# Sparse attention in a decoder layer: a copy of each closed compressed accumulator by ScalarE, and five probability tiles instead of six

## The chip, the cores and the metric

The kernel runs on all 8 cores of one Trainium2 chip. The batch holds 16 sequences; each core computes two of them from beginning to end, with no exchange between cores. The metric is the device time in microseconds of the slowest core.

## What is computed

One post-norm decoder layer: an input projection, two token mixers beside each other, gates, an output projection, layer norm, a SwiGLU feed-forward layer and a second layer norm. The change touches mixer A alone, the sparse attention (8 heads of 64 in 2 groups of 4, 2048 positions). Cut to what matters, for one head:

```python
# compressed branch: 127 compressed blocks (k_cmp, v_cmp)
p     = softmax(mask(q @ k_cmp.T / 8))          # (S, 127)
o_cmp = p @ v_cmp
p_slc = p @ overlap                             # (S, 32) importance of 32 blocks, summed over the group's 4 heads
idx   = top_k(forced(p_slc), 8)                 # 8 blocks of 64 keys per query and group
# selected branch: the same keys for the 4 heads of a group
o_slc = softmax(mask(q_rot @ k_s[idx].T / 8)) @ v_s[idx]
# window branch: the last 512 keys
o_win = softmax(mask(q_rot @ k_w.T / 8)) @ v_w
y_a   = g0 * o_cmp + g1 * o_slc + g2 * o_win
```

## The kernel before

Each sequence goes through six stages: projection for mixer A (np), sparse attention (na), differential attention (da), merge, output projection and feed-forward. An explicit barrier (`end_stage`) closes np and na on every engine. The change lies in stage na, of which there are two, one per sequence.

**Steps.** `nsa_steps` (L227) writes out by hand an order of 248 steps. A unit is a group and a block of 512 queries (Q = 0 to 3), so there are 8 units; in each, four heads follow one another. A step handles at most 1024 columns of scores, in one or two PSUM banks, of the window and selected branches. Compressed steps (`cmp_step`) are sprinkled between those of the unit before the one that they belong to: 32 per sequence, 4 for each unit, every second or third step (steps 0 to 3, then 7, 9, 11, 13; 25, 28, 31, 34; 53, 56, 59, 62; 89, 92, 95, 98; 131, 133, 135, 137; 149, 152, 155, 158; 177, 180, 183, 186). They have one bank of scores (512 columns). With the steps run matmuls of the next stage as filling (`fill`), 2 or 3 per step.

**PE** (`pe_na`, L856). In turn n it issues the scores of step n (`scores`, L877), then the transposes of step n-3 (`turns`), then the value matmuls of step n-3 (`values`, L901, and L898 for the compressed ones), then filling. Scores go in turn to three banks, 0 to 2, so a part of a step waits for the exponential three parts back (`nexp`).

**ACT** (`act_na`, L970). For each part of each step it waits for the scores (`nqk`) and writes exp(0.125 x) from PSUM to `PT[n % NPT]` (L977), a tile of 1024 bf16 columns. Before the first part it waits until the value matmuls of step n - NPT have read that tile (`npv`). When a filling tile is complete it copies it out of PSUM too (`dp_copy`, L1167 to L1180).

**POOL** masks some of the PT tiles (L1003, L1007, L1011) and so stands between the exponential and the value matmuls of a masked step.

**PSUM bank 6** holds, one after another, three kinds of thing: the accumulators of a compressed step (4 blocks of 97 fp32 columns: 64 values, 32 block importances, 1 sum), the transposed selection mask (`selT`) and the transposed output (`yT`). `sixth(signal, point)` (L905) makes PE wait, before it writes the bank, for the signal of the bank's last reader; for a compressed step that is `cev`, given by the multiplication that reads the accumulator last (L1055).

**DVE** (`dve_na`, L1016) closes the branches of a head in the order of the steps. `close_cmp` (L1043) is 4 to 6 short operations that depend on each other: the floor of the sum (L1047), its reciprocal (L1036), times the gate (L1038), the importances times the reciprocal (L1053, where Q > 0), the values times the scale into `ysum` (L1055, `cev`), and the sum over heads (L1058). After a group's fourth head `choose` (L1062 to L1077) finds the eighth-largest importance and writes the mask `nsel`; PE transposes it (L919), `masks` (L1079) copies it into the query tiles (L1084), and the next unit's scores (`unit_starts`) wait for that. `close_win` and `close_sel` (L1086 to L1104) read banks 5 and 4 and give those free (`wev`, `sev`); with the latter the head's output `ybf` is ready, which PE transposes (L929) and `keep_y` keeps (L1109). Eight filling tiles per sequence, done around steps 78 to 113, also need a rotary turn on DVE (L645 to L649).

```python
def sixth(signal, point):
    if readers:
        pe.wait_ge(*at(*readers[-1]))
    readers.append((signal, point))
```

Of the kernel before, what the change touches and what calls it, by code (L numbers as in the profile page):

```python
# [9 lines left out]
F32 = mybir.dt.float32  # L10
# [89 lines left out]
def make_consts():  # L100
# [60 lines left out]
SHARED = {  # L161
    "npp": "proj projV cmp1 cmp2", "nap": "nqk npv selT yT",
    "dpp": "dproj", "dap": "dqk dpv dyT gate", "mgp": "gm0 gm1 bra brb", "wop": "wo hpose",
    "ffp": "ffg ffu dn", "npa": "un_a gt xh sgm",
    "daa": "dexp gth yb", "dap_p": "dmask dsa dsd gfix", "lnp": "lnr lng_p", "mga": "sg0 sg1", "woa": "hbf h1T lnsq lnx",
    "npv": "un_v nrot hb x2 gT", "nav": "nsm cev wev sev nsel maskv ybf ya",
    "dpa": "dun_a", "dpv": "dun_v drot", "dav": "dsm dfree dss dy", "mgv": "mt0 mt1 mtd", "lnv": "zt lnstat lnh z2 AT",
# [46 lines left out]
UNITS = [(kind, j, tg) for kind, j in [("r", 0), ("r", 1), ("c", 0), ("c", 1)] + [("q", j) for j in range(4)]  # L214
         + [("k", 0), ("k", 1)] for tg in range(4)]
FREED = {"r": ("un_v",), "q": ("un_v",), "c": ("un_v", "un_a"), "k": ("un_v", "un_a")}
NPT = 6


def head_before(k1):  # L220
# [153 lines left out]
def emit(nc, es, known):  # L374
    M = Marks(nc, es, known)
    tick, land, at = M.tick, M.land, M.at
# [9 lines left out]
    def place(reg, name, shape, dt):  # L386
        n = 4 if dt == F32 else 2
        for d_ in shape[1:]:
            n *= d_
        off = (where[reg][0] + 63) // 64 * 64  # L390
        assert off + n <= where[reg][1], (name, off + n - where[reg][1])
        where[reg][0] = off + n
        return nc.alloc_sbuf_tensor_at(name, shape, dt, offset=off, align_bytes=64).ap()
# [3 lines left out]
    def pb(i):  # L397
        return ps[:, i, :]
# [73 lines left out]
    PT = [place("na1", f"PT{i}", [128, 1024], BF16) for i in range(NPT)]  # L472
    ysum = [place("na1", f"ysum{i}", [128, 4, 4, 64], F32) for i in range(2)]
    ytmp = place("na1", "ytmp", [128, 4, 64], F32)
    ybf = [place("na1", f"ybf{i}", [128, 4, 128], BF16) for i in range(2)]
    d4 = [place("na1", f"d4{i}", [128, 4], F32) for i in range(2)]
    r4 = [place("na1", f"r4{i}", [128, 4], F32) for i in range(2)]
# [378 lines left out]
    def pe_na(s):  # L856
# [25 lines left out]
        def values(n):  # L882
            st = steps[n]
            if st["masked"]:
                pe.wait_ge(*at("nmask", (s, n)))
            else:
                pe.wait_ge(*at("nexp", (s, n, len(parts[n]) - 1)))
            for kind, g, Q, hh, kb, c0, c1, off, mask, opens, closes in st["segs"]:
                k1 = (s, g, Q, hh)
                if kind == "cmp":  # L890
                    sixth("cev", k1)
                elif opens and k1 != (s, 0, 0, 0):
                    pe.wait_ge(*at({"win": "wev", "sel": "sev"}[kind], head_before(k1)))
                for c in range(c0, c1, 128):
                    qb = c // 128
                    p_ = PT[n % NPT][:, off + c - c0:off + c - c0 + 128]
                    if kind == "cmp":
                        mm = pe.matmul(pb(6)[:, 97 * qb:97 * qb + 97], lhsT=p_, rhs=VC[g][:, 0:97], start=True, stop=True)  # L898
                    else:
                        acc, v0 = (5, 2) if kind == "win" else (4, 0)  # L900
                        mm = pe.matmul(pb(acc)[:, 65 * qb:65 * qb + 65], lhsT=p_, rhs=VSW[:, kb, v0 + g, 0:65],  # L901
                                       start=opens and c == c0, stop=closes and c + 128 == c1, skip_group_check=True)
            mm.then_inc(*tick("npv", (s, n)))
# [65 lines left out]

    def act_na(s):  # L970
        steps = nsa_steps(s)
        for n, st in enumerate(steps):
            for i, (bank, w) in enumerate(nsa_parts(steps)[n]):
                act.wait_ge(*at("nqk", (s, n, i)))
                if n >= NPT and i == 0:
                    act.wait_ge(*at("npv", (s, n - NPT)))
                act.activation(out=PT[n % NPT][:, 512 * i:512 * i + w], in_=pb(bank)[:, 0:w], func=AF.Exp,  # L977
                               scale=0.125).then_inc(*tick("nexp", (s, n, i)))
            if st["fill"] and st["fill"][2] == 8:
                dp_copy(s, st["fill"][0])  # L980
        end_stage(act, "act", s, "na")
# [34 lines left out]
    def dve_na(s):  # L1016
# [26 lines left out]
        def close_cmp(k1):  # L1043
            s_, g, Q, hh = k1
            i = next(turn) % 2
            acc = pb(6)[:, 0:388].rearrange("p (q e) -> p q e", e=97)
            dve.tensor_scalar(out=d4[i][:], in0=acc[:, :, 96], scalar1=1e-30, scalar2=None, op0=ALU.max).then_inc(  # L1047
                *tick("nsm", (k1, "d")))
            dve.wait_ge(*at("nsm", (k1, "d")))
            sc = scale_of(k1, 0, d4[i][:], i)  # L1050
            if Q:
                to = pri if hh == 0 else pn
                dve.tensor_tensor(out=to[:], in0=acc[:, :, 64:96], in1=r4[i][:].unsqueeze(2).broadcast_to([128, 4, 32]),  # L1053
                                  op=ALU.mult).then_inc(*tick("nsm", (k1, "p")))
            dve.tensor_tensor(out=ysum[Q % 2][:, hh], in0=acc[:, :, 0:64], in1=sc, op=ALU.mult).then_inc(*tick("cev", k1))  # L1055
            if Q and hh:
                dve.wait_ge(*at("nsm", (k1, "p")))
                dve.tensor_tensor(out=pri[:], in0=pri[:], in1=pn[:], op=ALU.add).then_inc(*tick("nsm", (k1, "s")))  # L1058
                dve.wait_ge(*at("nsm", (k1, "s")))
# [796 lines left out]
```

## Time and profile before

| | us |
|---|---|
| median of three runs | 2789.86 |
| lowest and highest of the three | 2670.80, 3036.67 |
| the profiled execution, its own time | 2671.68 |
| its span on the slowest core (core 1) | 2670.2 |
| spans of the eight cores | 2654.4 to 2670.2 |

All rows below are of core 1. The first stage na runs from about 155 to 474 us of the span, the second from about 1466 to 1785. Engines: PE is TensorE's matmuls, PEld its weight loads, DVE is VectorE, ACT ScalarE, POOL GpSimd. A busy time is the sum of an engine's instruction times, where two that overlap both count: a matmul of 512 columns has a row of 0.38 us although the next begins 0.22 us after it, and an exponential of 512 columns a row of 0.60 us although the next begins 0.49 us after it. "Idle before" is the time in which the engine ran nothing ahead of an instruction, and "<-" names what the instruction waited for. When a wait is put down to an instruction of DVE, the line named is the one that ended nearest to the release.

### The profile page before, as it was taken

The page shows a single profiled execution, that of the slowest core. Times are in us where ns is not written, and L with a number is a line of the kernel's source. Part 1 is how long each engine was busy: PE and PEld are TensorE (multiplying, and loading weights), DVE is VectorE, ACT ScalarE, POOL GpSimd, SP SyncE. Part 2 cuts the span into 40 slices and gives each one's busy share as a digit, 9 for nine tenths or more (in the row PEclk, how much of TensorE's full clock was granted, in tenths as well). Part 3 has the DMA queues.
Part 4 walks back from the last instruction along what each step waited for, and adds up shares of the span by engine and source line. Part 5 has one row for each costly group of instructions (what it writes and reads, how often), then busy time and mean ns, then how long its engine had stood idle before and what let it go on. Part 6 is the DMA issues. An engine that isn't in the chain of part 4 may idle for free.

```text
span 2670.2 us, 50086 instructions; the slowest of 8 cores (2654.4 to 2670.2 us)
## 1 busy us (share of the span) xinstructions
PE 2436.6 (91%) x16544; PEld 1228.2 (46%) x16544; DVE 1214.6 (45%) x2616; ACT 1235.0 (46%) x1994; POOL 797.0 (30%) x1427
## 2 busy tenths in 40 slices
PE   4979899889998899999979888999999989999998
PEld 2455455444444444444435444544444444444443
DVE  3755652344557312211685565524435662122137
ACT  2358879777315310011524787987772252101112
POOL 1133443333107400010741444433330262000118
PEclk9989999999999999999989899999999999999999
DMA  9620121601304352051664201224013316311502
GB/s 186 80 29 2 17 24 15 88 10 13 76 9 95 69 70 32 8 76 24 169 144 55 29 6 19 26 36 63 9 13 79 64 34 89 40 16 16 83 16 119
DMA packets 177479, 136.93 MB, mean 51 GB/s; under 512 B 89168, under 2 KB 162000, under 8 KB 176720
## 3 DMA queue, kind: packets, MB, share of 16 engines
q0 software_dynamic: 158736, 70.14, 22.5%
q1 hardware_dynamic: 18496, 63.59, 7.6%
q8 instruction: 144, 2.36, 0.4%
q14 instruction: 103, 0.84, 0.1%
HBM read 183.38 MB, written 16.78 MB: 75 GB/s over the span
## 4 chain that ended last, share of the span: by engine, by line
PE 76%; DVE 11%; issue 5%; ACT 4%; DMA 2%; POOL 1%; DVEq 1%; POOLq 0%; ACTq 0%; SPq 0%
PE ps L1645 11%; PE ps L1614 11%; PE ps L1619 11%; PE ps L577 8%; PE ps L877 6%; PE ps L1210 4%; PE ps L949 4%; PE ps L1224 4%; PE ps L901 3%; PE ps L1530 3%; PE ps L1194 2%; PE ps L1405 2%; PE ps L1413 2%; PE ps L941 2%; DMA xf<-x 1%
## 5 line engine op out<-in xcount | busy, mean ns | idle before, releaser
L977 ACT ACTIVATE PT<-ps 128x512 bf16<-128x512 f32 (+1 forms) x912 | 476.9, 601 | 113.9 <-PE ps L877 107.5
L1659 ACT ACTIVATE sgt<-ps 128x512 bf16<-128x512 f32 x176 | 105.1, 597 | 625.9 <-PE ps L1614 625.9
L1683 DVE TENSOR_TENSOR AT<-ps,sgt 128x512 bf16<-128x512 f32 x176 | 121.8, 692 | 504.1 <-PE ps L1619 473.6
L1614 PE MATMUL ps<-h1T,wgub 128*128 128x512 bf16 x1408 | 337.7, 383 | 5.8 <-DMA wgub<-wgu 5.8
L1619 PE MATMUL ps<-h1T,wgub 128*128 128x512 bf16 x1408 | 334.1, 380 | 0.0
L1273 ACT ACTIVATE DT<-ps 128x1024 bf16<-128x1024 f32 (+1 forms) x288 | 276.5, 979 | 99.4 <-PE ps L1194 98.0
L1645 PE MATMUL ps<-WDN,AT 128*128 128x512 bf16 x1408 | 306.8, 379 | 0.0
L1596 POOL DMA_DIRECT2D wgub<-wgu x44 | 38.8, 882 | 713.2 <-PE ps L1619 572.5
L1007 POOL TENSOR_SCALAR_AFFINE_SELECT PT<-PT 128x128 bf16<-128x128 bf16 x512 | 148.8, 314 | 319.0 <-ACT PT L977 318.7
L1614 PEld LDWEIGHTS ps<-h1T,wgub 128*128 128x128 bf16 x1408 | 138.1, 99 | 172.1 <-issue 11.5
L1619 PEld LDWEIGHTS ps<-h1T,wgub 128*128 128x128 bf16 x1408 | 138.4, 98 | 168.4 <-issue 4.0
L1645 PEld LDWEIGHTS ps<-WDN,AT 128*128 128x128 bf16 x1408 | 137.2, 98 | 162.8
L877 PE MATMUL ps<-Tq,KE 96*128 96x512 bf16 (+3 forms) x640 | 188.3, 357 | 8.8 <-ACT PT L977 3.6
L949 PE MATMUL ps<-xT,dwbuf 128*128 128x512 bf16 x640 | 191.7, 385 | 0.0
L1210 PE MATMUL ps<-VD,DT 128*128 128x129 bf16 x2176 | 179.6, 223 | 8.4 <-DVE ac L1339 5.4
L901 PEld LDWEIGHTS ps<-VSW,PT 128*128 128x128 bf16 x3296 | 153.0, 99 | 70.4 <-issue 22.4
L901 PE MATMUL ps<-VSW,PT 128*128 128x65 bf16 x3296 | 175.0, 195 | 10.9 <-POOL PT L1007 5.8
L1210 PEld LDWEIGHTS ps<-VD,DT 128*128 128x128 bf16 x2176 | 134.5, 99 | 73.2 <-issue 51.3
L577 PE MATMUL ps<-xT,wbuf 128*128 128x512 bf16 x640 | 144.3, 386 | 21.5 <-SPq L570 11.1
L1224 PE MATMUL ps<-xT,mwbuf 128*128 128x512 bf16 x512 | 146.1, 388 | 8.7 <-ACT gth L1282 8.6
L1339 DVE COPY ac<-ps 128x387 f32<-128x387 f32 (+1 forms) x96 | 43.6, 509 | 178.1 <-PE ps L1210 177.1
L1530 PE MATMUL ps<-WO,MT 128*128 128x512 bf16 x512 | 119.8, 391 | 0.0
(193 smaller groups left out, 3411.7 us busy)
## 6 DMA issues: line engine op xcount, KB each, us to landing
wgub<-wgu POOLq DMA_DIRECT2D x44, 512.0 KB, 5.5
xf<-x SPq DMA_DIRECT2D x32, 512.0 KB, 4.9
z2acc<-x SPq DMA_DIRECT2D x32, 512.0 KB, 7.0
out<-z2acc SPq DMA_DIRECT2D x32, 512.0 KB, 2.7
WDN<-wdn POOLq DMA_DIRECT2D x44, 256.0 KB, 13.4
mwbuf<-wgm POOLq DMA_DIRECT2D x32, 256.0 KB, 4.9
wbuf<-wn POOLq DMA_DIRECT2D x20, 256.0 KB, 8.7
dwbuf<-wd POOLq DMA_DIRECT2D x20, 256.0 KB, 5.1
```

The lines of the kernel that those rows point to most:

```text
L577: mm = pe.matmul(pb(bank)[0:width, :], lhsT=w[:, k, :], rhs=xT[:, k, tg * 512:(tg + 1) * 512], start=k == 0, stop=k == 7)
L877: mm = pe.matmul(pb(bank)[:, off % 512:off % 512 + c1 - c0], lhsT=left, rhs=right, start=True, stop=True)
L901: mm = pe.matmul(pb(acc)[:, 65 * qb:65 * qb + 65], lhsT=p_, rhs=VSW[:, kb, v0 + g, 0:65], start=opens and c == c0, stop=closes and c + 128 ...
L949: mm = pe.matmul(pb(fill_bank(m)), lhsT=dwbuf[i][:, k, :], rhs=xT[:, k, tg * 512:(tg + 1) * 512], start=k == 0, stop=k == 7)
L977: act.activation(out=PT[n % NPT][:, 512 * i:512 * i + w], in_=pb(bank)[:, 0:w], func=AF.Exp, scale=0.125).then_inc(*tick("nexp", (s, n, i)))
L1210: mm = pe.matmul(pb(4 + i // 3)[:, i % 3 * 129:i % 3 * 129 + 129], lhsT=DT[n % NDT][:, p0:p0 + 128], rhs=VD[:, kb, st["H"], 0:129], start= ...
L1224: mm = pe.matmul(pb(7), lhsT=mwbuf[t % 4][:, k, :], rhs=xT[:, k, tg * 512:(tg + 1) * 512], start=k == 0, stop=k == 7)
L1273: act.activation(out=DT[n % NDT][:].rearrange("p (c q) -> p c q", c=2)[:, :, 0:w], in_=ps[:, b:b + 2, 0:w], func=AF.Exp, scale=0.125).then ...
L1530: mm = pe.matmul(pb(b + hf), lhsT=MT[:, kc, tt * 128:(tt + 1) * 128], rhs=WO[:, kc, hf * 512:(hf + 1) * 512], start=kc == 0, stop=kc == 7)
L1614: mm = pe.matmul(pb(b), lhsT=wgub[j % 3][:, k, 0:128], rhs=h1T[:, k, cs], start=k == 0, stop=k == 7)
L1619: mm = pe.matmul(pb(b + 1), lhsT=wgub[j % 3][:, k, 128:256], rhs=h1T[:, k, cs], start=k == 0, stop=k == 7)
L1645: mm = pe.matmul(pb(b + hf), lhsT=AT[:, jj, tt * 128:(tt + 1) * 128], rhs=WDN[:, jj, hf * 512:(hf + 1) * 512], start=jj == 0, stop=jj == 10)
```

## The change

After it, ACT copies the accumulator of a compressed step from bank 6 to an SBUF tile `cacc` (128 x 4 x 97 fp32), in its turn for step n, for a compressed step n - 4, ahead of the exponentials of step n. The copy waits for the value matmuls of that step and, as there is a single `cacc`, for the `cev` of the compressed step before it. PE's `sixth` waits for the copy (`cacc`) where it waited for `cev`. DVE's `close_cmp` waits for the copy and reads `cacc`. The SBUF room comes from one of the six PT tiles, so that an exponential of step n waits for the value matmuls of step n - 5, not n - 6.

```diff
-NPT = 6
+NPT = 5
@@ emit
+    cacc = place("na1", "cacc", [128, 4, 97], F32)
@@ pe_na, values(n)
                 if kind == "cmp":
-                    sixth("cev", k1)
+                    sixth("cacc", k1)
@@ act_na(s)
+        closed = []
         for n, st in enumerate(steps):
+            before = steps[n - 4]["segs"][0] if n >= 4 else (None,)
+            if before[0] == "cmp":
+                k1 = (s, before[1], before[2], before[3])
+                act.wait_ge(*at("npv", (s, n - 4)))
+                if closed:
+                    act.wait_ge(*at("cev", closed[-1]))
+                closed.append(k1)
+                act.copy(out=cacc[:].rearrange("p q e -> p (q e)"), in_=pb(6)[:, 0:388]).then_inc(*tick("cacc", k1))
             for i, (bank, w) in enumerate(nsa_parts(steps)[n]):
@@ dve_na, close_cmp(k1)
-            acc = pb(6)[:, 0:388].rearrange("p (q e) -> p q e", e=97)
+            acc = cacc
+            dve.wait_ge(*at("cacc", k1))
```

The signal `cacc` counts on the semaphore that ACT's other signals of this stage share.

## Rows read from the trace of the kernel before

**Rows 1.** The page: span, and busy time of each engine with its share

```profile
span 2670.2 us, 50086 instructions; the slowest of 8 cores (2654.4 to 2670.2 us)
PE 2436.6 (91%) x16544; PEld 1228.2 (46%) x16544; DVE 1214.6 (45%) x2616; ACT 1235.0 (46%) x1994; POOL 797.0 (30%) x1427
```

**Rows 2.** Busy time by stretch: the two stages na

```profile
155.00:474.00 319.00, 281.06 (x2881) 160.74 (x2881) 163.46 (x545) 259.70 (x513) 131.95 (x396) 0.95 0.16 18
1466.00:1785.00 319.00, 281.68 (x2876) 160.60 (x2875) 162.49 (x541) 259.71 (x513) 132.13 (x397) 0.95 0.15 18
```

**Rows 3.** Waits in 155 to 474 us: us in total, times, longest

```profile
ACT PT L977 <- PE ps L877: 52.3, 70, 5.2
PE ps L898 <- DVE ysum L1055: 8.1, 8, 1.6
PE ps L898 <- DVE r L1036: 2.7, 2, 1.6
```

**Rows 4.** Groups by form, ACT, 155 to 474 us: exponentials of two widths

```profile
L977 ACT ACTIVATE PT<-ps 128x512 bf16<-128x512 f32 x432 | 232.5, 612 | 55.7 <-PE ps L877 52.3 <-PE ps L901 0.2
L977 ACT ACTIVATE PT<-ps 128x256 bf16<-128x256 f32 x24 | 9.6, 402 | 0.0
```

**Rows 5.** Timeline, ACT, around compressed steps 177 to 186 (start us, us)

```profile
390.33 0.89 ACT L977 ACTIVATE PT<-ps 128x512 bf16<-128x512 f32 x2
391.42 1.08 ACT L977 ACTIVATE PT<-ps 128x512 bf16<-128x512 f32 x2 [0.19 <-PE ps L877]
392.74 0.60 ACT L977 ACTIVATE PT<-ps 128x512 bf16<-128x512 f32 x1 [0.24 <-PE ps L877]
...
396.71 1.09 ACT L977 ACTIVATE PT<-ps 128x512 bf16<-128x512 f32 x2 [0.23 <-PE ps L877]
```

**Rows 6.** Timeline, PE, the same place

```profile
390.88 0.60 PE L877 MATMUL ps<-Tq,KW 96*128 96x512 bf16 x3
391.32 0.41 PE L901 MATMUL ps<-VSW,PT 128*128 128x65 bf16 x8
391.56 0.81 PE L949 MATMUL ps<-xT,dwbuf 128*128 128x512 bf16 x3
```

**Rows 7.** Timeline around step 34, its group's fourth compressed head, until the output's transpose

```profile
206.34 4.27 ACT L977 ACTIVATE PT<-ps 128x512 bf16<-128x512 f32 x8
207.34 0.33 PE L898 MATMUL ps<-VC,PT 128*128 128x97 bf16 x4
207.78 0.16 DVE L1047 TENSOR_SCALAR d<-ps 128x4 f32<-128x4 f32 x1 [0.73 <-PE ps L898]
212.59 0.43 DVE L1103 TENSOR_TENSOR ybf<-ysum,ytmp 128x256 bf16<-128x256 f32 x1
213.35 0.38 PE L929 MATMUL ps<-ident,ybf 128*128 128x128 bf16 x4 [1.34 <-DVE ybf L1103]
214.78 2.20 ACT L977 ACTIVATE PT<-ps 128x512 bf16<-128x512 f32 x4 [1.93 <-PE ps L877]
```

**Rows 8.** Timeline, the first unit: compressed steps 7 to 13 and what follows

```profile
172.75 0.16 DVE L1047 TENSOR_SCALAR d<-ps 128x4 f32<-128x4 f32 x1 [0.59 <-PE ps L898]
...
177.87 0.33 PE L898 MATMUL ps<-VC,PT 128*128 128x97 bf16 x4 [1.56 <-DVE ysum L1055]
...
183.58 0.38 PE L919 MATMUL ps<-ident,nsel 128*32 128x128 bf16 x4 [2.01 <-DVE r L1036]
...
186.58 1.01 PE L877 MATMUL ps<-Tq,KW 96*128 96x512 bf16 x3 [2.37 <-DVE r L1036]
```

**Rows 9.** Timeline, steps 95 and 98, among the rotary turns

```profile
282.88 0.33 PE L898 MATMUL ps<-VC,PT 128*128 128x97 bf16 x4 [1.06 <-DVE ysum L1055]
287.64 0.33 PE L898 MATMUL ps<-VC,PT 128*128 128x97 bf16 x4 [1.57 <-DVE r L1036]
288.77 1.57 ACT L977 ACTIVATE PT<-ps 128x512 bf16<-128x512 f32 x3 [1.69 <-PE ps L877]
```

**Rows 10.** Groups of DVE, 155 to 474 us: PSUM operand beside SBUF operand

```profile
L1093 DVE TENSOR_TENSOR ysum<-ysum,ytmp 128x256 f32<-128x256 f32 x32 | 13.9, 435 | 3.3
L1055 DVE TENSOR_TENSOR ysum<-ps,rg 128x256 f32<-128x256 f32 x32 | 13.4, 418 | 0.8
L1058 DVE TENSOR_TENSOR pri<-pri,pn 128x128 f32<-128x128 f32 x18 | 5.5, 308 | 0.0
L1053 DVE TENSOR_TENSOR pn<-ps,r 128x128 f32<-128x128 f32 x18 | 5.3, 292 | 1.9
```

**Rows 11.** Busy time by stretch: the granted clock (PEclk, third number from the end)

```profile
186.50:191.00 4.50, 4.42 (x31) 2.88 (x32) 1.67 (x7) 2.17 (x4) 1.12 (x5) 0.51 0.00 0
213.30:218.00 4.70, 4.65 (x56) 2.93 (x56) 2.04 (x7) 3.20 (x7) 2.16 (x9) 1.00 0.00 0
262.00:266.00 4.00, 4.00 (x30) 2.26 (x29) 1.47 (x5) 2.70 (x6) 1.08 (x4) 0.57 0.03 6
```

More of the change, by code:

```diff
@@ L163 @@
     "dpp": "dproj", "dap": "dqk dpv dyT gate", "mgp": "gm0 gm1 bra brb", "wop": "wo hpose",
-    "ffp": "ffg ffu dn", "npa": "un_a gt xh sgm",
+    "ffp": "ffg ffu dn", "npa": "un_a gt xh sgm cacc",
     "daa": "dexp gth yb", "dap_p": "dmask dsa dsd gfix", "lnp": "lnr lng_p", "mga": "sg0 sg1", "woa": "hbf h1T lnsq lnx",
```

## The prediction, made before the changed kernel was run

> **What bounds the kernel now.** I read the page first. PE is busy in 91% of the span, no other engine in half of it [rows 1], so an edit pays or costs where PE is kept waiting. The change lies in the two stages na alone, and the view by stretches shows a different picture there: of 319 us each, PE is busy 281 and ACT 260, DVE 163 [rows 2]. ACT is at 81%, and its rows overlap by a tenth of a microsecond each, so it has little room. The waits show how the two are tied: ACT's idle time before exponentials is 52 us, nearly all of it for PE's scores, in 70 pieces [rows 3]. The timeline shows what those pieces are. Most are short, 0.19 to 0.24 us beside compressed steps [rows 5], where PE and ACT run in step with each other and neither has a reserve. A few are long, 1.9 us ahead of step 42 [rows 7] and more around the first unit [rows 8], where PE itself waits for a chain on DVE. So a stage na has three regimes: PE and ACT in lockstep, a DVE chain at the end of each block selection, and the start with its bare chain. PE's waits for the compressed accumulator, the thing that the change addresses, are 8.1 and 2.7 us in ten places of one stage [rows 3].
>
> **Five tiles for six: nothing.** An exponential of step n will wait for the values of step n-5. But its own scores are issued by PE in turn n, and PE issued the values of step n-4 in turn n-1. The wait for the scores thus always ends after that for the tile, with five tiles as with six. If that reading were wrong, one step of lookahead would be lost; the code leaves no place for it, and I put 0 on it.
>
> **The copy on ACT.** 64 copies, 32 per stage, of 388 columns. The trace has two widths of exponential: 612 ns for 512 columns, 402 ns for 256 [rows 4], so 0.82 ns a column and 510 ns for a row of 388. Of a row 0.11 us lies under the next instruction (a pair of exponentials takes 1.08 us with rows of 0.60, [rows 5]), so a copy takes 0.40 us of ACT at least, 0.51 at most. 32 copies are 13 to 16 us of ACT per stage, and ACT goes from 260 to about 276 of 319.
>
> What of it reaches PE? I take the lockstep stretch from 389 to 397 us. There ACT is idle for about 0.22 us once per compressed step [rows 5], and the copy fits that far. But PE looks ahead only three parts: its second part of step 182, at about 391.1 us in the group that begins at 390.88, needs the exponential that began at 390.33 and ended at 390.93. With the copy in front that one ends at 391.33, 0.2 us late for PE, which runs without a gap here [rows 6]. Bounds: 0 (all in ACT's gaps) and 0.40 (all late); I take 0.25, between what PE's slack and what ACT's gap give. 20 of a stage's 32 compressed steps lie in such stretches (25 to 34, 53 to 62, 131 to 137, 149 to 158, 177 to 186): **+5.0 us per stage**, bounds 0 and 8.
>
> **DVE starts later.** Today `close_cmp` starts 0.4 us after the last value matmul is issued. In [rows 7], values of step 34 from 207.34, DVE at 207.78. Afterwards it waits for a copy that stands in ACT's queue between the exponentials of steps 37 and 38. These are the fourth and fifth of the eight from 206.34 on, 0.53 us apart, so the copy could start at about 208.45 and DVE at 208.95: 1.2 us later. Where ACT is idle, as in the first unit, the copy starts at once and DVE is only 0.5 us later. Queued behind `close_cmp` on DVE are `choose`, `close_win` and `close_sel`, for which PE waits at few places only: DVE has idle time before most closings. After a fourth head, however, the chain runs through: from 207.78 DVE works until the output of 212.59, PE waits 1.34 us for it and ACT 1.93 us for PE [rows 7]. There the whole lateness lands on PE. Six selections per stage: two in units with Q = 1 (0.5 each, ACT idle, [rows 8]), two with Q = 2 (1.1 each), two with Q = 3, where the transpose is due three steps after the last copy and half of the 1.2 is hidden (0.6 each). **+4.4 us per stage**, bounds 2 and 7.
>
> **The waits that go.** In the first unit PE's wait of 1.56 us at 177.87 ends earlier, but behind it stands the wait for `nsel` (2.01) and that for the mask (2.37), both at the end of one DVE chain [rows 8]. Going earlier into that queue gains nothing. The opening is the same: today PE fills bank 6 and DVE closes it in turn, every 2 us; afterwards copy and closing alternate on the single `cacc`, again about 2 us. Among the rotary turns PE waits 1.06 and 1.57 us for DVE, and ACT 1.69 us behind it [rows 9]. There the freed bank lets PE go on, but ACT takes over the wait: its copy must wait for the `cev` of the previous closing, and DVE is just as late. By the rows the copy of step 98 could start at about 287.5 us and the exponential behind it at 287.9 instead of 288.77. I take **-0.5 us per stage**, bounds 0 and -3.
>
> **DVE's own operations.** Does reading `cacc` make them shorter? Multiplication of 256 columns takes 418 ns from PSUM, an addition of 256 in SBUF 435; of 128 columns 292 and 308 [rows 10]. So nothing is gained, and nothing lost to speak of. The Trainium skill says otherwise (Perfetto Trace Analysis, Optimizing Scalar/DVE Operations): VectorE's access costs about 60 ns on SBUF and 125 on PSUM. By that rule each of four PSUM reads would be 65 ns shorter, up to 17 us of DVE over 64 closings, and the sum below would be lower by some 3 us, the part in the selection chains. The pairs in [rows 10] show no such difference, and the sum goes without it.
>
> **The clock.** After PE's long idle time before 186.5 us the granted clock of the next 4.5 us was 0.51, the lower of the two levels, 1.2 GHz; around 262 us it was 0.57 over 4 us [rows 11]. After the 1.34 us wait at 213 it stayed 1.00. Stretching waits of that size by a microsecond may cost some the clock. One such fall costs about 1.7 us: 4.0 us at 0.57 lack 0.43 of themselves [rows 11]. I take one per stage: **+1.7 us**, bounds 0 and 7 (four places).
>
> **Sum.** Per stage 5.0 + 4.4 - 0.5 + 1.7 = 10.6, twice 21.2, less a little for what ACT's delays and DVE's delays hide of each other ahead of a selection (about 2): +19. Against the profiled execution's own 2671.68 us (span 2670.2 and 1.5 around it) that is 2691 us, +0.7%. The median shown, 2789.86, lies 118 above that execution; the lowest run, 2670.80, agrees with it, and I forecast on that level. Nothing else of the program is touched: transfers of the following stages are issued by fill tiles and would move with them.
>
> **Rivals.**
> 1. *The freed bank pays* (faster). PE's waits for the accumulator vanish, 10.8 us per stage, and the copy fits into ACT's 52 us of idle time [rows 3]: at most 22 us, 2650. For it: the waits are real. The Trainium skill's advice points the same way: groups should rotate through banks so that evacuation overlaps the next group's matmuls (Perfetto Trace Analysis, Matmuls). Against it: most of these waits have a DVE chain behind them that stays. Chance 0.10 for 2650 to 2666.
> 2. *Hidden on both sides*: the copies vanish in ACT's gaps and DVE's lateness in its idle time, 2666 to 2676. Against it: the 1.93 us at step 42 with no reserve before it [rows 7]. Chance 0.15.
> 3. *ACT is the bound*: each of 64 copies costs its whole 0.51 us, 33 us, with the selection chains 9: about 2713. For it: in [rows 7] ACT runs eight exponentials without a gap. Chance 0.14 for 2708 to 2725.
> 4. *DVE's lateness reaches PE at every closing* (slower by over 2%): 1.2 us at 64 closings, because `wev`, `sev` and the next copy's wait for `cev` hand it on: 77 us, 2748. It decides from 0.84 us per closing (54 of 64). Against it: DVE is busy half of the stage [rows 2]. Chance 0.03.
>
> The forecast itself, 2676 to 2708, has 0.58. The range of 8 in 10 is 2664 to 2716: it takes in rival 2, most of 3, and a little of 1. Slower by over 2%, about what a measurement can tell from no change, begins at 2725, faster by over 2% at 2618; the freed bank can't give 54 us, so faster has 0.01, slower 0.04, within 2% 0.95.
>
> **What would show it.** ACT: 64 copies with rows of about 0.51 us, busy about 275 in a stage na; PE's waits for L1055 gone, and none in their place. First `close_cmp` operations 0.5 to 1.2 us later after their value matmuls. A stage na of 325 to 330 us, with the waits before the transposes (L919, L929) longer than before. If the stages last 319 us or less, the terms for ACT and DVE were too large; if the exponentials wait for `cev`, rival 4 is under way.

## The result, and the profile after

| | before | changed |
|---|---|---|
| median of four runs, us | 2730.33 | 2860.23 |
| lowest and highest, us | 2669.74, 3036.67 | 2698.87, 3046.64 |
| the profiled execution, us | 2671.68 | 2701.28 |
| spans of the eight cores, us | 2654.4 to 2670.2 | 2678.5 to 2699.8 |

The ratio of changed to before is 1.0107, 95% interval 1.0078 to 1.0136: the change costs 1.1%, 28.6 us of 2671.68. The medians say little here: in two of the changed kernel's four runs the cores of one die were granted a clock of 0.80 to 0.82 where the others had 0.97, two runs of the kernel before lie 4.5 and 14% above its lowest, and the ratio leaves all four out.

The page of the changed kernel, on its slowest core, and the busy time by stretch of the two stages na on core 1, the core of the rows before:

```profile
span 2699.8 us, 50342 instructions; the slowest of 8 cores (2678.5 to 2699.8 us)
PE 2446.0 (91%) x16544; PEld 1228.2 (45%) x16544; DVE 1224.9 (45%) x2616; ACT 1256.4 (47%) x2058; POOL 802.0 (30%) x1427
```

```profile
155.00:487.00 332.00, 285.74 (x2883) 160.84 (x2881) 168.15 (x545) 270.54 (x545) 136.26 (x397) 0.94 0.15 18
1465.00:1795.00 330.00, 285.70 (x2855) 161.96 (x2853) 167.17 (x544) 268.14 (x546) 134.59 (x393) 0.94 0.14 18
```

The program has 64 instructions more, all on ACT (1994 in [rows 1], 2058 now). ACT's busy time in a stage rises from 260 [rows 2] to 268 or 270 us, in windows 11 to 13 us longer; by the two pages it grows by 21.4 us for 64 copies, 10.7 per stage, since a copy's row overlaps the next instruction's. PE does the same work, in 285.7 instead of 281 to 282 us of rows, at a granted clock of 0.94 instead of 0.95.

How much longer a stage is can be read without choosing a window. The view of one line gives the first and the last start of the exponentials. The two stages, kernel before and then changed, core 1:

```profile
L977 ACT ACTIVATE PT<-ps x456: 377/597/719, 155.7 to 470.3; 128x512 bf16<-128x512 f32 x148, 128x256 bf16<-128x256 f32 x4
L977 ACT ACTIVATE PT<-ps x456: 377/597/753, 1467.0 to 1783.6; 128x512 bf16<-128x512 f32 x148, 128x256 bf16<-128x256 f32 x4
```

```profile
L987 ACT ACTIVATE PT<-ps x456: 377/603/769, 156.3 to 483.2; 128x512 bf16<-128x512 f32 x148, 128x256 bf16<-128x256 f32 x4
L987 ACT ACTIVATE PT<-ps x456: 377/603/762, 1474.3 to 1800.4; 128x512 bf16<-128x512 f32 x148, 128x256 bf16<-128x256 f32 x4
```

314.6 us became 326.9, and 316.6 became 326.1: +12.3 and +9.5 us on this core. Taken the same way on all eight cores (from the first part of step 0 to the first part of step 247), the stages are 13.3 and 11.5 us longer, 12.4 in the mean. Twice that is 24.8 us of the 27.3 that the cores' spans grew by in the mean. So the loss lies in the stages na; what lies outside them adds about 2 us, and the metric takes the slowest core, which was core 1 before and core 3 afterwards.

The waits of the changed kernel, core 1, 155 to 487 us (us in total, times, longest), and one of the kernel before, 155 to 474 us, for comparison:

```profile
PE ps L877 <- ACT PT L977: 3.9, 7, 1.7
```

```profile
ACT PT L987 <- PE ps L878: 43.8, 49, 6.4
DVE d L1058 <- ACT cacc L982: 27.7, 17, 5.5
PE ps L878 <- ACT PT L987: 12.3, 22, 1.9
...
PE ps L920 <- DVE r L1046: 6.7, 2, 3.4
...
ACT cacc L982 <- DVE ysum L1066: 5.3, 6, 1.7
...
PE ps L899 <- ACT cacc L982: 3.2, 6, 1.0
...
ACT cacc L982 <- DVE r L1046: 1.9, 1, 1.9
...
PE ps L899 <- DVE r L1046: 1.2, 1, 1.2
```

Three things are to be seen. PE's waits for the accumulator fell from 8.1 and 2.7 us [rows 3] to 3.2 us and a rest of 1.2 for DVE: that part of the change works. But PE now waits 12.3 us for exponentials, in 22 places, where it waited 3.9 in seven. And ACT waits 5.3 and 1.9 us for DVE's `cev`, a wait that it never had. The groups of ACT and DVE that changed:

```profile
L982 ACT COPY cacc<-ps 128x388 f32<-128x388 f32 x32 | 15.9, 496 | 11.5 <-DVE ysum L1066 5.3 <-PE ps L899 2.0 <-DVE r L1046 1.9
L1066 DVE TENSOR_TENSOR ysum<-cacc,rg 128x256 f32<-128x256 f32 x32 | 14.5, 454 | 0.8
...
L1058 DVE TENSOR_SCALAR d<-cacc 128x4 f32<-128x4 f32 x32 | 6.9, 214 | 29.5 <-ACT cacc L982 27.7 <-PE ps L878 1.0 <-DVE ysum L1104 0.7
```

The copy takes 496 ns, against the 510 worked out. Reading SBUF made DVE's multiplication no shorter: 454 ns in the mean, 418 from PSUM [rows 10]. Most of them still take about 420 (the median over the eight cores is 424); a quarter take over 500. Why those are long is open.

The place of [rows 7] in the changed kernel (timeline; value matmuls, copy and closing of step 34, the output, its transpose, the exponentials behind it), and the granted clock right after it:

```profile
210.26 0.33 PE L899 MATMUL ps<-VC,PT 128*128 128x97 bf16 x4
211.17 0.56 ACT L982 COPY cacc<-ps 128x388 f32<-128x388 f32 x1
211.83 0.21 DVE L1058 TENSOR_SCALAR d<-cacc 128x4 f32<-128x4 f32 x1 [1.05 <-ACT cacc L982]
216.72 0.42 DVE L1114 TENSOR_TENSOR ybf<-ysum,ytmp 128x256 bf16<-128x256 f32 x1
217.44 0.58 PE L930 MATMUL ps<-ident,ybf 128*128 128x128 bf16 x4 [2.34 <-DVE ybf L1114]
219.89 1.08 ACT L987 ACTIVATE PT<-ps 128x512 bf16<-128x512 f32 x2 [3.95 <-PE ps L878]
```

```profile
217.40:221.00 3.60, 3.56 (x29) 2.33 (x30) 1.62 (x5) 1.08 (x2) 0.00 (x0) 0.57 0.00 0
```

DVE sits idle for 1.05 us until the copy and starts 1.57 us after the first value matmul, where it was 0.44 [rows 7]: 1.1 us later. PE's wait is 2.34 us where it was 1.34, and behind it the clock is granted at 0.57, mostly the lower level, where it was 1.00 before [rows 11]. ACT's idle time grew from 1.93 to 3.95. Such waits don't always lower the clock: of the 16 executions of this place (eight cores, two stages) 12 show it, after waits of 2.3 us each, and in turn 165, the same place of the second group, 7 of 16 after waits of 2.17 us. In the kernel before, with 0.9 to 1.35 us, none of the 32 does. Turn 165 on core 1, from the transpose on:

```profile
382.19 0.38 PE L930 MATMUL ps<-ident,ybf 128*128 128x128 bf16 x4 [2.17 <-DVE ybf L1114]
```

```profile
382.20:386.00 3.80, 3.80 (x44) 2.29 (x44) 1.53 (x5) 2.39 (x5) 0.79 (x3) 1.00 0.00 0
```

### The profile page after: what moved, and what is told of

Its sections match the earlier page's. It is cut to its first block, busy times and chain, and to the rows that moved or that the text cites. A ratio compares the mean times of both kernels' runs of the same rounds, so it can differ in the third digit from the quotient of the medians.

```text
span 2699.8 us, 50342 instructions; the slowest of 8 cores (2678.5 to 2699.8 us)
## 1 busy us (share of the span) xinstructions
PE 2446.0 (91%) x16544; PEld 1228.2 (45%) x16544; DVE 1224.9 (45%) x2616; ACT 1256.4 (47%) x2058; POOL 802.0 (30%) x1427
## 4 chain that ended last, share of the span: by engine, by line
PE 74%; DVE 11%; issue 5%; ACT 5%; DMA 3%; POOL 1%; DVEq 1%; POOLq 0%; ACTq 0%; SPq 0%
PE ps L1656 11%; PE ps L1625 11%; PE ps L1630 11%; PE ps L578 7%; PE ps L878 6%; PE ps L1221 4%; PE ps L950 4%; PE ps L1235 4%; PE ps L902 3%; PE ps L1541 3%; PE ps L1205 2%; PE ps L1424 2%; PE ps L1416 2%; ACT PT L987 2%; PE ps L942 1%
## 5 line engine op out<-in xcount | busy, mean ns | idle before, releaser
L1625 PEld LDWEIGHTS ps<-h1T,wgub 128*128 128x128 bf16 x1408 | 138.0, 99 | 171.2 <-issue 10.6
L902 PEld LDWEIGHTS ps<-VSW,PT 128*128 128x128 bf16 x3296 | 153.1, 99 | 73.3 <-issue 27.3
```

The lines of the kernel that those rows point to most:

```text
L1625: mm = pe.matmul(pb(b), lhsT=wgub[j % 3][:, k, 0:128], rhs=h1T[:, k, cs], start=k == 0, stop=k == 7)
```

## The experiments

My theory after the result: three causes, ACT's load, DVE's lateness ahead of the selections, and the lower clock behind the waits that this stretches. The rival: ACT's load is the whole loss. All times by place below are of one profiled execution each: the start of the first exponential of a step, counted from step 0, less the same in the kernel before, as a mean over 16 (eight cores, two stages). From step 121 on the 16 values have a standard deviation of 1.5 to 2.5 us, so their means are good to about half a microsecond, and a difference between two kernels to somewhat less than one.

| kernel | step 24 | 53 | 121 | 148 | 247 | ratio to before, 95% interval |
|---|---|---|---|---|---|---|
| changed kernel | 1.9 | 4.9 | 6.1 | 7.8 | 12.4 | 1.0107, 1.0078 to 1.0136 |
| five tiles alone | 0.2 | 0.2 | 0.0 | 0.0 | 0.0 | 1.0002, 0.9976 to 1.0028 |
| ACT's load alone | 0.2 | 1.1 | 2.4 | 2.7 | 4.2 | 1.0019, 1.0002 to 1.0036 |
| DVE's lateness alone | 1.9 | 3.7 | 4.1 | 4.8 | 6.7 | 1.0057, 1.0034 to 1.0081 |
| fourth head direct | 1.5 | 2.8 | 2.7 | 4.1 | 7.2 | 1.0065, 1.0040 to 1.0089 |
| changed, extra matmuls | -0.4 | 1.5 | 2.0 | 2.0 | 5.8 | 1.0039, 1.0020 to 1.0058 |
| before, extra matmuls | -2.1 | -2.2 | -2.7 | -5.2 | -4.8 | 0.9947, 0.9912 to 0.9983 |
| changed, later selection | 1.6 | 1.7 | 2.1 | 3.8 | 5.8 | 1.0058, 1.0026 to 1.0090 |
| before, later selection | 0.0 | -1.2 | -1.0 | -1.0 | -2.1 | 0.9974, 0.9950 to 0.9998 |
| two SBUF tiles | -0.3 | 3.3 | 3.3 | 3.8 | 8.1 | 1.0035, 1.0000 to 1.0069 |
| before, both helpers | -2.2 | -3.5 | -3.3 | -5.7 | -6.5 | 0.9897, 0.9839 to 0.9955 |
| copies for Q = 0 alone | 0.2 | 0.1 | -0.7 | -1.2 | -0.8 | 0.9998, 0.9955 to 1.0040 |
| changed, both helpers | -0.5 | -0.5 | 0.0 | -0.3 | 1.9 | 0.9972, 0.9943 to 1.0001 |

The intervals of the last four are the widest; for these the times by place are the sharper measure.

**Five tiles alone.**

```diff
-NPT = 6
+NPT = 5
```

> The kernel before with five probability tiles and nothing else of the change. My theory: the ratio to the kernel before is 1.000 (0.998 to 1.002), because PE issues the values of step n-4 before the scores of step n, so the wait for a tile never ends last. Rival (a step of lookahead is lost): 1.003 or more, with exponentials that wait for the value matmuls.

1.0002, and 0.0 us in the stage. The tile costs nothing, as the order of PE's issue said.

**ACT's load alone.** To the changed kernel:

```diff
-    sixth("cacc", k1)
+    sixth("cev", k1)
-    act.wait_ge(*at("cev", closed[-1]))
-    act.copy(out=cacc[...], in_=pb(6)[:, 0:388])
+    act.wait_ge(*at("cacc", closed[-1]))
+    act.copy(out=cacc[...], in_=selvalid[...][:, 0:388])
-    acc = cacc
-    dve.wait_ge(*at("cacc", k1))
+    acc = pb(6)[:, 0:388].rearrange("p (q e) -> p q e", e=97)
```

> ACT's load alone: at the place of each of the 64 copies ACT copies 388 columns of a constant SBUF tile, VectorE reads the accumulator from PSUM as before, and PE waits for VectorE as before. Five tiles. My theory (three terms: ACT's load in the lockstep stretches, VectorE's lateness ahead of the selections, and the lower clock after the longer stalls): only the first term, +5 us per stage, 10 to 12 us, ratio 1.004 to 1.005. Rival, ACT's load is the whole loss: +25 us or more, 1.009 to 1.011.

The stages grew by 4.2 us each, 8.4 together; the ratio says 5 us with an interval from 0.5 to 9.6. The copies here are even a little longer than the real ones, 524 ns, as ACT's groups of this kernel show:

```profile
L988 ACT ACTIVATE PT<-ps 128x512 bf16<-128x512 f32 (+1 forms) x456 | 238.7, 607 | 40.8 <-PE ps L878 37.0 <-PE ps L902 0.6
L983 ACT COPY cacc<-selvalid 128x388 f32<-128x388 f32 x32 | 16.8, 524 | 8.6 <-PE ps L899 8.6
```

16.8 us of ACT cost 4.2 us of the stage, a quarter. ACT's idle time for PE's scores shrank from 52.3 us [rows 3] to 37.0, and 8.6 us of idle time now stand ahead of the copies instead; what idle time went hides part of the copies. The rival, ACT as the whole cause, falls. One limit: the copies here wait for the value matmuls of step n - 4, and those wait for DVE's `cev` as before, so ACT's queue can stand still behind a closing in this run too. The load isn't quite alone.

**DVE's lateness alone.** To the changed kernel, with `sixth("cev", k1)`, without the wait for `cev` on ACT, and with DVE reading PSUM:

```diff
-    act.copy(out=cacc[...], in_=pb(6)[:, 0:388]).then_inc(*tick("cacc", k1))
+    act.copy(out=cacc[:, 0, 0:1], in_=selvalid[:, 0, 0:1]).then_inc(*tick("cacc", k1))
-    acc = cacc
+    acc = pb(6)[:, 0:388].rearrange("p (q e) -> p q e", e=97)
     dve.wait_ge(*at("cacc", k1))
```

> VectorE's lateness alone: ACT copies one column of a constant tile at the place of each copy, and close_cmp waits for that, but reads PSUM; PE waits for VectorE as before. Five tiles. My theory: lateness of 0.2 to 0.8 us in front of the six selections of a stage, 3 us per stage, the clock after them 2 to 4 us, and the small instruction on ACT 1 to 2 us: +12 to +18 us, ratio 1.0045 to 1.007. Rival (ACT's load is the whole loss): +3 us, 1.001.

6.7 us per stage and 1.0057, 15 us: DVE's starting behind ACT's queue costs more than ACT's load does. But this run isn't the changed kernel's lateness alone. The one-column copy takes ACT 200 ns, PE waits longer for the bank than before, and ACT stands 11.2 us ahead of its small copies. The rows: that wait, and the place of step 34 (value matmuls, closing, the output's transpose):

```profile
ACT cacc L979 <- PE ps L899: 11.2, 11, 1.6
```

```profile
211.34 0.33 PE L899 MATMUL ps<-VC,PT 128*128 128x97 bf16 x4 [0.30 <-DVE ysum L1063]
212.16 0.16 DVE L1055 TENSOR_SCALAR d<-ps 128x4 f32<-128x4 f32 x1 [0.76 <-ACT cacc L979]
217.65 0.38 PE L930 MATMUL ps<-ident,ybf 128*128 128x128 bf16 x4 [1.65 <-DVE ybf L1111]
```

DVE starts 0.82 us after the first value matmul here, 1.57 in the changed kernel, and PE waits 1.65 us, not 2.34. At this place the run holds only about a third of the lateness; ahead of step 16, on the other hand, it loses 1.4 us where the changed kernel loses 0.2. So 4.2 and 6.7 can't be taken for two parts of the 12.4.

**Fourth head direct.** For the compressed heads after which DVE selects blocks (Q > 0, hh = 3), the changed kernel with the old way:

```diff
-    sixth("cacc", k1)
+    sixth("cev" if Q and hh == 3 else "cacc", k1)
-    if before[0] == "cmp":
+    if before[0] == "cmp" and not (before[2] and before[3] == 3):
-    acc = cacc
-    dve.wait_ge(*at("cacc", k1))
+    acc = pb(6)[:, 0:388].rearrange("p (q e) -> p q e", e=97) if Q and hh == 3 else cacc
+    if not (Q and hh == 3):
+        dve.wait_ge(*at("cacc", k1))
```

> The changed kernel, but the fourth compressed head of a unit with a selection (12 of 64 closings) is read by VectorE from PSUM, without a copy, and PE waits for VectorE there. My theory: the selection chains are as early as before apart from what the first three heads hand on, and the clock does not fall after step 41: of the 27 us some 12 to 17 come back, ratio to before 1.004 to 1.006. Rival (ACT's load is the whole loss): 12 of 64 copies less, 5 us back, 1.009.

1.0065 and 7.2 us: undoing 12 of 64 closings gives back 5.2 of 12.4 us per stage. I had expected 12 to 17 us back in all and 1.004 to 1.006; it was 10 us. By steps 24 and 53 1.5 and 2.8 us are still there, so most of the loss by step 24 isn't undone by the fourth head alone; that the first three heads hand lateness on is my reading of it.

**Extra matmuls ahead of the long waits.** In the changed kernel ahead of the waits of turns 19, 20, 41, 143, 144 and 165; in the kernel before of turns 19, 20, 143 and 144 (12 matmuls in turns 19 and 143 of the changed kernel, 8 in the kernel before, 9 in turns 20 and 144, 8 in turns 41 and 165):

```diff
+def keep_busy(n, count):
+    m = steps[n]["fill"][0]
+    pe.wait_ge(*at("dun_a", (s, m - 1)))
+    for _ in range(count):
+        pe.matmul(pb(fill_bank(m + 1)), lhsT=xT[:, 0, 0:128], rhs=xT[:, 0, 0:512], start=True, stop=True)
```

> The changed kernel, with extra matmuls of 512 columns (8 to 12, results unused) that PE issues into a drained filling bank ahead of its longest waits: turns 19, 20, 41, 143, 144 and 165 of a stage. It tests the term of the clock: in the changed kernel PE runs at the lower level after those waits. My theory: the granted clock stays at the upper level there, the waits end at the same time, and 5 to 8 us per stage come back: ratio to before 1.005 to 1.008. Rival, the lower clock costs nothing since other engines are waited for anyway: 1.0107 as before, or more by the extra work.

> The kernel before with the same extra matmuls ahead of its waits in turns 19, 20, 143 and 144 (8 or 9 each). My theory: the lower clock after steps 20 and 144 goes, 3 to 5 us per stage: ratio 0.996 to 0.998. Rival (the clock costs nothing): 1.000 to 1.002.

The two kernels have become shorter by 6.6 and 4.8 us per stage, by doing work of no use. What the helper does is seen in the busy time by stretch of 184 to 189 us (PE, PEld, DVE, ACT, POOL, clock, DMA), first in the kernel before, then in that with extra matmuls:

```profile
184.00:189.00 5.00, 2.63 (x19) 1.52 (x19) 3.25 (x10) 1.08 (x2) 0.47 (x2) 0.51 0.00 0
```

```profile
184.00:189.00 5.00, 4.21 (x34) 1.99 (x33) 4.07 (x16) 0.19 (x2) 0.57 (x3) 1.00 0.00 0
```

0.51 became 1.00, and `nsel` is ready at the same time after the stage's start as before (mean of the 16: 0.0 us later). In the changed kernel, after the place of step 34, and with PE's timeline of the first such wait:

```profile
217.40:221.00 3.60, 3.60 (x40) 1.97 (x39) 1.65 (x7) 3.54 (x8) 2.12 (x8) 1.00 0.04 9
```

```profile
181.81 2.75 PE L918 MATMUL ps<-xT 128*128 128x512 bf16 x12
185.23 0.38 PE L926 MATMUL ps<-ident,nsel 128*32 128x128 bf16 x4 [0.67 <-DVE r L1056]
```

The wait was 3.25 us in the changed kernel; here 2.75 us of it are filled and 0.67 left, and DVE is no earlier. So the lower clock has a price of its own, and it is paid by PE's work after the wait. But much of it was there before the change: the change's own share is the difference of the two gains, 6.6 - 4.8 = 1.8 us per stage, good to about one. The Trainium skill says that the matmul engine scales its power with its use, so that matmuls should run back to back (Perfetto Trace Analysis, Matmul Optimizations); by that rule, the trace agrees: where the waits of turns 19 and 143 were filled, the granted clock of the 6 us from the mask's transpose on is 1.00 in all 64 executions (two kernels, two turns, eight cores, two stages); where they weren't, it is 0.50 to 0.74 in all 64. In turns 41 and 165, as shown, an unfilled wait didn't always lower it.

**Later selection.** For Q = 2 DVE runs `choose` after the `close_sel` that follows, which gives the output that PE waits for in turns 41 and 165; the mask is due later. In the changed kernel and in the one before:

```diff
-    if Q and hh == 3:
+    if Q == 2 and hh == 3:
+        held.append((s, g, Q))
+    elif Q and hh == 3:
         choose((s, g, Q))
 ...
     close_sel(k1)
+    if held:
+        choose(held.pop())
```

> The changed kernel, but for units with Q = 2 VectorE finds the eighth-largest importance (choose) after the close_sel that follows and no longer ahead of it; the mask is due ten turns later. It tests the chain at steps 34 and 158. My theory: the output for PE's transpose is ready 2 us earlier, the waits of 2.3 us in turns 41 and 165 and the lower clock after them go, 5 us per stage: ratio to before 1.006 to 1.008. Rival (lateness of VectorE isn't the cause there): no change, 1.0107.

> The kernel before with the same order of VectorE's work. My theory: PE's wait of 1.3 us at these two places per stage goes, 2 to 3 us per stage, ratio 0.998. It tells how much of what the order gives back in the changed kernel is the change's own loss: the difference between the two.

6.6 us per stage come back in the changed kernel, 2.1 in the one before. The difference, 4.5 us per stage, is the change's own price at two of six selections, the clock behind them included. By place it is 4.6: between steps 36 and 43 and between 160 and 170 the changed kernel loses 2.4 and 2.2 us. The timeline of the changed kernel with this order, at the place of step 34:

```profile
211.39 0.21 DVE L1058 TENSOR_SCALAR d<-cacc 128x4 f32<-128x4 f32 x1 [1.05 <-ACT cacc L982]
...
214.43 0.43 DVE L1114 TENSOR_TENSOR ybf<-ysum,ytmp 128x256 bf16<-128x256 f32 x1
```

```profile
215.11 0.38 PE L930 MATMUL ps<-ident,ybf 128*128 128x128 bf16 x4 [0.46 <-DVE pri L1074]
```

DVE's closing is as late as in the changed kernel (it waits the same 1.05 us for the copy), but the output starts 3.0 us behind it instead of 4.9, and PE's wait shrinks from 2.34 to 0.46 us. What a microsecond of lateness costs thus depends on what hangs behind it.

**Two SBUF tiles.** The changed kernel with `cacc0` and `cacc1` in turn and four probability tiles:

```diff
-NPT = 5
+NPT = 4
-    if closed:
-        act.wait_ge(*at("cev", closed[-1]))
+    if len(closed) >= 2:
+        act.wait_ge(*at("cev", closed[-2]))
```

> The changed kernel with two SBUF tiles for the accumulator, so that ACT's copy waits for the cev of the closing before last, and four probability tiles to make room (by the run with five, a tile more or less costs nothing). It tests the wait that ACT took over: 7 us of ACT's idle time per stage ahead of copies is for VectorE. My theory: most of it stands where VectorE's chain is the limit, so 1 to 2 us per stage come back, ratio to before 1.009 to 1.010. Rival, ACT's wait is what holds up PE (1.9 us in turn 17 and again in turn 141): 4 us per stage, 1.0075.

4.3 us per stage come back: the rival's number, not mine. That four tiles cost as little as five isn't tested by itself. The first instructions of ACT in the stage show where, in the changed kernel and then in this one:

```profile
161.76 0.48 ACT L982 COPY cacc<-ps 128x388 f32<-128x388 f32 x1 [0.79 <-DVE ysum L1066]
...
163.69 0.48 ACT L982 COPY cacc<-ps 128x388 f32<-128x388 f32 x1 [0.46 <-DVE ysum L1066]
...
165.72 0.48 ACT L982 COPY cacc<-ps 128x388 f32<-128x388 f32 x1 [1.06 <-PE ps L902]
```

```profile
159.98 0.49 ACT L982 COPY cacc<-ps 128x388 f32<-128x388 f32 x1
...
161.31 0.53 ACT L982 COPY cacc<-ps 128x388 f32<-128x388 f32 x1
162.62 0.48 ACT L982 COPY cacc<-ps 128x388 f32<-128x388 f32 x1 [0.27 <-PE ps L899]
```

With two tiles the opening's copies no longer wait for DVE, and by step 8 the stage is 2.2 us ahead of the kernel before, by step 24 still 2.2 ahead of the changed kernel. The rival named turns 17 and 141, and its places are only half right. Of the 4.3 us, 1.9 are there by step 8. By step 18, just behind turn 17, the lead has grown to 4.2 us, but by step 20, behind PE's wait for the mask, 2.3 are left: that chain on DVE takes the rest back. Another 1.1 come among the rotary turns (steps 75 to 104) and 1.3 between steps 121 and 148. With one tile ACT blocks, and everything in its queue: at 343 us of the changed kernel the copy of step 137 waits 1.73 us for `cev`, the exponential behind it too, and PE waits for that (two of PE's rows and the copy between them):

```profile
341.98 0.27 PE L878 MATMUL ps<-Tq,KE 96*128 96x256 bf16 x1
344.13 0.38 PE L878 MATMUL ps<-Tq,KE 96*128 96x384 bf16 x2 [1.88 <-ACT PT L987]
```

```profile
343.00 0.48 ACT L982 COPY cacc<-ps 128x388 f32<-128x388 f32 x1 [1.73 <-DVE ysum L1066]
```

**Copies for Q = 0 alone**, among them the longest waits of PE for the bank:

```diff
-    sixth("cacc", k1)
+    sixth("cev" if Q else "cacc", k1)
-    if before[0] == "cmp":
+    if before[0] == "cmp" and not before[2]:
```

(and DVE reads PSUM for the others, without a wait for `cacc`).

> The changed kernel, with the copy for the compressed heads of units with Q = 0 alone (steps 0 to 3 and 89 to 98 of a stage), where PE's waits for the accumulator are the longest; the other 24 closings of a stage read PSUM, and PE waits for VectorE there. My theory: 0 in the opening (one accumulator in turn), -1 to 0 us per stage among the rotary turns: ratio 0.999 to 1.000. Rival, the freed bank pays where PE waited for it: 5 us per stage, 0.996.

-0.8 us per stage, 0.9998: with one tile the copy hardly pays even there. It is +0.1 by step 16, so the opening gives nothing, and -1.0 between steps 75 and 138, around the rotary turns. `nsel` of the first selection is ready at the same time as in the kernel before.

**Both helpers**, on the kernel before and on the changed one:

> The kernel before with both helpers: the extra matmuls in turns 19, 20, 143 and 144, and choose after the next close_sel for Q = 2. My theory: the two act at different places and add: 4.8 and 2.0 us per stage, ratio 0.995. If they hide each other, 0.996 to 0.997.

> The changed kernel with both helpers (extra matmuls in turns 19, 20, 143 and 144, choose after the next close_sel for Q = 2). With the run of the kernel before with both it gives the change's price where the clock and one kind of selection chain are out of play. My theory: what is left is ACT's load, 4 us per stage, and the lateness at the other four selections, 4 us: 15 to 18 us between the two, ratio to before 1.001 to 1.002. Rival (the chains and the clock were no cause of their own): the full 27 us between the two, 1.005.

On the kernel before they give -6.5 us per stage, nearly the sum of -4.8 and -2.1. This beats both kernels: 0.9897, interval 0.9839 to 0.9955. Its page:

```profile
span 2656.7 us, 50230 instructions; the slowest of 8 cores (2642.2 to 2656.7 us)
PE 2442.4 (92%) x16612; PEld 1230.6 (46%) x16612; DVE 1214.3 (46%) x2616; ACT 1234.9 (46%) x1994; POOL 796.7 (30%) x1427
```

The span, 2656.7 against 2670.2, is 0.5% shorter, so I take the gain as 0.5%, the upper end of the interval, and leave open whether it is more. On the changed kernel the helpers leave +1.9 us per stage. The distance between the two, 1.9 + 6.5 = 8.4 us per stage or 17 us, is within the 15 to 18 expected: the change's price where the clock and the Q = 2 selections hardly count. The ratio for the changed kernel, 0.9972, came out better than the expected 1.001 to 1.002; its interval, 0.9943 to 1.0001, doesn't reach them, while 1.9 us per stage would be 1.0014. That is left open.

## Why the prediction was right and wrong

Forecast: 2691 us, range 2664 to 2716. By the ratio the change makes 2671.68 us into 2700 us, inside that range; the median of the four runs, 2860.23 us, is far outside. The direction and the verdict (within 2%) were right; the loss was 28.6 us, not 19. Two steps failed: the level, which put the median outside the range, and the 0.5 us for each selection of a unit with Q = 1.

- **The level.** "The lowest run agrees with it, and I forecast on that level": this failed for the number as shown. Runs of both kernels lie up to 14% higher, the table said so beforehand (3036.67), and the range, which was for a median of a few runs, held no term for them.

The sum by place, in us per stage (measured as in the table above; the forecast's terms are put where the sum had them, 10.6 in all before the overlap):

| steps | what lies there | forecast | changed kernel | ACT's load alone | lateness alone |
|---|---|---|---|---|---|
| 0 to 16 | the opening, closings for Q = 1 | 0 | 0.2 | 0.2 | 1.4 |
| 16 to 24 | first selection, Q = 1 | 0.5 | 1.7 | 0.0 | 0.5 |
| 24 to 36 | lockstep, four copies | 1.0 | 0.8 | 1.0 | 0.1 |
| 36 to 43 | output behind the selection for Q = 2 | 1.1 and clock | 2.4 | 0.1 | 1.7 |
| 43 to 66 | lockstep, four copies | 1.0 | 0.7 | 0.8 | 0.2 |
| 66 to 75 | mask for Q = 3 | 0.6 | 0.7 | -0.5 | 0.7 |
| 75 to 138 | rotary turns, copies of the second group | 1.0 - 0.5 | -0.8 | 0.9 | 0.2 |
| 138 to 148 | selection, Q = 1 | 0.5 | 2.1 | 0.2 | 0.1 |
| 148 to 160 | lockstep, four copies | 1.0 | 0.8 | 0.8 | 0.1 |
| 160 to 170 | output behind the selection for Q = 2 | 1.1 and clock | 2.2 | 0.1 | 1.0 |
| 170 to 247 | lockstep, mask for Q = 3 | 1.6 | 1.6 | 0.6 | 0.8 |

- **Five tiles: nothing.** Right, 0.0 us.
- **The copy on ACT: +5.0 per stage.** Near: 496 ns for 510, and 4.2 us by the load run, at the places named: 1.0, 0.8 and 0.8 us for four copies in lockstep, where I had 1.0. ACT's busy time was too high, 276 against 268 to 270: a copy added 0.33 us to it, not 0.40 to 0.51.
- **DVE starts later, Q = 1: 0.5 each.** This is the term that failed. "Where ACT is idle, as in the first unit, the copy starts at once and DVE is only 0.5 us later" isn't what happened. The copies of steps 9, 11 and 13 stand 1.0, 0.6 and 1.2 us (means of the 16) in ACT's queue for the `cev` of the closing before, so the lateness adds up: the closings of steps 7, 9, 11 and 13 start 0.4, 0.6, 1.1 and 1.1 us later after the stage's start, and `nsel` is 1.5 us late. On core 1, `nsel` of the kernel before and of the changed one, in stages whose first exponentials start at 155.7 and 156.3 us (1.35 us later):

```profile
183.10 0.23 DVE L1076 TENSOR_SCALAR nsel<-pn 128x128 bf16<-128x128 f32 x1
```

```profile
185.05 0.23 DVE L1087 TENSOR_SCALAR nsel<-pn 128x128 bf16<-128x128 f32 x1
```

  The exponentials lose 1.7 and 2.1 us at the two places, 3.8 where the sum had 1.0. That 2.8 us is as much as the whole difference between 12.4 and the forecast's 9.6 per stage (10.6 less the overlap). With copies for Q = 0 alone `nsel` isn't late, so the lateness comes from the copies for Q = 1. How much of the 3.8 is the one SBUF tile and how much the place in ACT's queue is open.
- **Q = 2 with the clock: 2.2 and 1.7.** Measured 4.6 by place and 4.5 by the later selection, against 3.9. The lateness at step 34 was 1.1 us, as forecast, and the clock's own share, 1.8 us per stage, agrees with 1.7 as well as a number good to a microsecond can; the fall after step 41 was one of the places named.
- **Q = 3: 0.6 each.** Steps 66 to 75 give 0.7. This was right.
- **The waits that go: -0.5 per stage.** The copies for Q = 0 alone gave -0.8, from the rotary turns and not from the opening, as forecast, and in the first unit the DVE chain took back what PE gained, as forecast. What I left out is that copy and closing needn't alternate: a second SBUF tile gives back 4.3 us per stage. How much gain of the freed bank stands in the changed kernel against the new wait on ACT wasn't measured by itself.
- **DVE's own operations: nothing lost.** Nearly: 454 ns for 418 and 214 for the 160 of the first operation, 32 times each, are 2.9 us of DVE per stage, in part on the selection chains. The rule of the Trainium skill that I weighed (Perfetto Trace Analysis, Optimizing Scalar/DVE Operations: less access time on SBUF) would have had them shorter; the measurement decides against it here. I also counted four reads of the accumulator per closing for it; `close_cmp` has three, two where Q = 0.
- **The overlap of 2 us** that I took off was for delays hiding each other ahead of a selection. The places behind selections cost as much as forecast or more, so none shows.
- **Luck.** The sum came within 3 us per stage because the lockstep and rotary places cost 2 us less than forecast while the selections of Q = 1 cost 2.8 us more.
- **Rivals.** The freed bank (1) needed the second tile, and even then the change stayed a loss. ACT as the bound (3) fell with the load run: a quarter of ACT's copies reached the stage. DVE's lateness at every closing (4) fell too: between steps 24 and 36 the changed kernel loses 0.8 us, as much as the load alone, with DVE about 1.1 us later at each closing. The sign that I had named for it, a wait for `cev` in ACT's queue, was there all the same, so it was a poor sign. Outside the stages some 2 us came on each core, 1.4 of them ahead of the first stage na, where the two kernels do the same work, and the slowest core was another one; that part stays open.

## What to carry to other kernels

An evacuation moved to another engine is paid in three places: in that engine's queue, in the lateness of whoever reads the copy, and in the waits that the mover takes over. Here the load by itself cost 4 of 12 us, and the largest single miss was the lateness ahead of a selection, where each copy waited for the closing before it. Before giving a copy to an engine that feeds PE, ask what stands behind the copy in that engine's queue, and give it two destination tiles, so that it never waits for the reader of the last one. Where PE waits for a chain of another engine, first look whether something in the chain can go behind what PE waits for; in the changed kernel, 6.6 us per stage came back by the order of DVE's work at two selections and 4.3 by a second tile.

## What the runs showed of the hardware

- Matmuls of no use, put ahead of PE's waits, made the kernel before faster by 9 to 14 us (0.9947, -4.8 us per stage): the granted clock of 184 to 189 us went from 0.51 to 1.00. How long PE waited doesn't alone tell whether the clock falls: after 0.9 to 1.35 us (turns 41 and 165, kernel before) it stayed at 1.00 in 32 of 32 executions, after 1.6 us (turn 41, lateness run) it was lower in 11 of 16, after 2.17 us (turn 165, changed kernel) in 7 of 16, after 2.3 us (turn 41) in 12 of 16. I had expected the price of a low clock, but not that it could be bought back.
- A copy of 388 fp32 columns takes ACT 496 ns from PSUM and 524 ns from SBUF; DVE's multiplication of 256 fp32 columns 418 ns from PSUM and 454 ns from SBUF (means of 32 on core 1).
- 16.8 us of added copies per stage on ACT, which was busy 81% of it, cost the stage 4.2 us.
